# Smaller clears of two scratch tensors, and another order of the gated delta stage

**Profile.** How to read it: one execution, slowest core, us unless ns; L and a number is a source line. 1 busy time by engine, 2 the same in 40 slices (tenths; PEclk the granted TensorE clock), 3 DMA queues, 4 the chain that set the end, 5 groups by cost and what they waited for, 6 DMA issues and landing times.

```text
span 3088.1 us, 29529 instructions
## 1 busy us (share of the span) xinstructions
PE 2762.7 (89%) x11772; PEld 1558.2 (50%) x11772; DVE 971.5 (31%) x2237; ACT 391.1 (13%) x778; POOL 111.6 (4%) x207
## 2 busy tenths in 40 slices
PE   7698979999998799999948989966998999999998
PEld 3346555444434454545424656456884465444443
DVE  0146342111135521212262416475423214101003
ACT  1023120000000100000000412031110011000000
POOL 1000000000010000000011000101200000000000
PEclk9898989999999899999979985977878999999999
DMA  9420169999991389999946020003113231121220
GB/s 345 173 82 3 34 241 420 429 428 428 427 419 43 150 351 429 428 428 428 427 173 130 1 78 1 15 12 69 36 24 136 78 126 42 67 82 58 78 82 27
DMA packets 128207, 573.67 MB, mean 186 GB/s; under 512 B 26224, under 2 KB 48991, under 8 KB 103412
## 3 DMA queue, kind: packets, MB, share of 16 engines
q1 hardware_dynamic: 109552, 505.27, 41.0%
q0 software_dynamic: 13312, 47.48, 4.8%
q10 hardware_dynamic: 5252, 19.66, 1.6%
HBM read 525.42 MB, written 46.97 MB: 185 GB/s over the span
## 4 chain that ended last, share of the span: by engine, by line
PE 69%; DMA 11%; DVE 10%; another core or an unknown queue 3%; issue 3%; PEld 1%; ACT 1%; POOL 0%; SPq 0%; PEldq 0%; DVEq 0%; POOLq 0%; ACTq 0%
PE products L992 11%; PE products L211 10%; PE products L2531 10%; DMA ring<-in_expert_w_up_dram 8%; PE products L2627 7%; PE products L981 6%; PE products L1011 5%; PE products L163 3%; PE products L607 2%; PE products L2016 2%; PE products L431 2%; PE products L414 2%; PE products L2085 1%; DMA arena<-in_expert_w_down_dram 1%
## 5 line engine op out<-in xcount | busy, mean ns | idle before, releaser
L211 PE MATMUL products<-ring,xT 128*128 128x512 f32 (+3 forms) x960 | 371.9, 549 | 14.5 <-DVE arena L178 8.2
L2531 PE MATMUL products<-xT,ring 128*128 128x512 f32 x640 | 281.9, 602 | 3.7 <-issue 2.1
L211 PEld LDWEIGHTS products<-ring,xT 128*128 128x128 f32 x960 | 176.0, 195 | 207.8 <-issue 197.6
L992 PE MATMUL products<-ring,arena 128*64 128x512 f32 x1056 | 240.2, 594 | 36.0 <-issue 18.3
L981 PEld LDWEIGHTS products<-arena 128*128 128x128 f32 x2048 | 236.7, 195 | 39.5 <-issue 24.3
L981 PE MATMUL products<-arena 128*128 128x128 f32 x2048 | 242.8, 280 | 14.5 <-DVE arena L1356 14.5
L1011 PE MATMUL products<-arena 128*64 128x512 f32 x544 | 230.2, 602 | 0.0
L992 PE MATMUL products<-arena 128*64 128x512 f32 x992 | 227.3, 595 | 1.3 <-DVE arena L1391 1.3
L2627 PE MATMUL products<-ring,arena 128*128 128x512 f32 x512 | 221.8, 594 | 2.9 <-DVE arena L2653 2.4
L1011 PE MATMUL products<-ring,arena 128*64 128x512 f32 x480 | 215.8, 603 | 6.5 <-DMA arena<-in_expert_w_down_dram 6.5
L163 PE MATMUL products<-ident,arena 128*128 128x128 f32 (+1 forms) x676 | 103.5, 319 | 119.4 <-DVE arena L284 36.4
(11 more groups left out here) (417 smaller groups left out, 2724.6 us busy)
## 6 DMA issues: line engine op xcount, KB each, us to landing
ring<-in_expert_w_gate_dram SPq DMA_DIRECT2D x34, 2048.0 KB, 16.3
arena<-in_expert_w_down_dram SPq DMA_DIRECT2D x34, 2048.0 KB, 18.1
ring<-in_expert_w_up_dram SPq DMA_DIRECT2D x32, 2048.0 KB, 21.5
arena<-in_expert_w_up_dram SPq DMA_DIRECT2D x32, 2048.0 KB, 18.0
arena<-in_expert_w_gate_dram SPq DMA_DIRECT2D x30, 2048.0 KB, 13.6
ring<-in_expert_w_down_dram SPq DMA_DIRECT2D x30, 2048.0 KB, 13.8
ring<-in_w_ff_dram SPq DMA_DIRECT2D x16, 2048.0 KB, 8.0
expert_rows<-arena ACTq DMA_DIRECT2D x28, 512.0 KB
```

Of the source, the lines that this page charges most:

```text
L211: mm = E.eng.matmul(E.bank(n)[:, 0:width], xT[:, k, P * t:P * t + P], w[:, k, 0:width], start=(k == 0), stop=(k == KD - 1))
L992: out.append(E.eng.matmul(bank[SB * i:SB * i + SB, :], m.xsT[:, k, SB * u:SB * u + SB], w[:, k, :], start=(k == 0), stop=(k == KD - 1)))
L2531: mm = E.eng.matmul(E.bank(n)[:, 0:tokens], w[:, k, P * c:P * c + P], xT[:, k, :], start=(k == 0), stop=(k == KD - 1))
```

**Starting point.**

| what | us |
|---|---|
| median of three runs | 3093.49 (3093.23 to 3094.64) |
| the profiled execution, its own time | 3089.93 |
| its span | 3088.1 |
| TensorE busy in the span | 2762.7 (89%) |
| VectorE's wait for the clears, up to 146.5 us | 102.9 |
| slot rows, issue (at 36.0 us) to landing, 12,800 KB | 48.0 |
| block images, issue (at 37.4 us) to landing, 5,120 KB | 77.1 |
| expert rows, 4,864 KB, issued at | 56.7 |
| VectorE's rotary work of the first two parts | 146.7 to 163.3 |
| VectorE's wait for the first retention product of TensorE | 41.1 |
| delta stage, TensorE from the first level to the last output | 2108.4 to 2326.1 |
| `solve` of step 0 on VectorE, behind the evictions of keys and queries (2082.8 to 2087.8) | 2087.8 to 2096.9 |
| step 1: level 0, level 1, level 2, keep | 9.8, 8.0, 5.5, 2.8 |
| step 1: values, outputs, state | 10.7, 14.8, 2.8 |
| preparation of step 2 on TensorE, from 2142.3 us | 8.6 |

**Reference program.**

```python
def gdn_direction(q, k, v, g, beta):            # 6 heads, width 64, two directions
    ...
    gc = jnp.cumsum(g.reshape(b, h, nc, L), axis=-1)
    a = jnp.where(strict, jnp.einsum('bhnld,bhnsd->bhnls', kb, k) * lmask, 0.0)
    t = lax.linalg.triangular_solve(a + eye, jnp.broadcast_to(eye, a.shape),
                                    left_side=True, lower=True, unit_diagonal=True)
    u = jnp.einsum('bhnls,bhnse->bhnle', t, v * beta[..., None])
    wk = jnp.einsum('bhnls,bhnsd->bhnld', t, kb * jnp.exp(gc)[..., None])
    attn = jnp.where(incl, jnp.einsum('bhnld,bhnsd->bhnls', q, k) * lmask, 0.0)
    ...
    def step(state, xs):
        u_c, w_c, a_c, qd_c, ks_c, gl_c = xs
        v_new = u_c - jnp.einsum('bhld,bhde->bhle', w_c, state)
        o = jnp.einsum('bhld,bhde->bhle', qd_c, state) + jnp.einsum('bhls,bhse->bhle', a_c, v_new)
        state = state * jnp.exp(gl_c)[..., None, None] + jnp.einsum('bhld,bhle->bhde', ks_c, v_new)
        return state, o
```

**Modification.** Three things. The clear of the slot rows leaves out the first 2,048 rows, and that of the expert rows all above row 2,048; it goes over 128 partitions with 2 rows each instead of 76 with 16 each. The gather of expert rows names the first 2,048 rows as its source. In the delta stage, level 0 of step s+1 stands between values and outputs of step s, and levels 1 and 2 and keep of step s+1 behind the state of step s and the preparation of step s+2; `solve` of step 0 stands on VectorE ahead of the evictions of step 1's keys and queries instead of behind them.

```diff
--- before.py
+++ after.py
@@ -698,10 +698,9 @@
             even_part_out(E, i, t)
         if i == 0:
             s.wait_ge(K.rows_zero, 1)
-            per = 16
-            parts = (JOBS * SB - NO_ROW) // per
-            s.dma_start(K.ys_dram[NO_ROW:, :].rearrange("(p r) d -> p r d", r=per),
-                        m.zero[0:parts].unsqueeze(1).to_broadcast([parts, per, D])).then_inc(K.rows_stored, 16)
+            per = (NE * SB - NO_ROW) // P
+            s.dma_start(K.ys_dram[NO_ROW:NE * SB, :].rearrange("(p r) d -> p r d", r=per),
+                        m.zero.unsqueeze(1).to_broadcast([P, per, D])).then_inc(K.rows_stored, 16)
         if i == TURNED:
             copy_out(E, rope_out(m)[0:2 * RH])
             s.wait_ge(K.small_dve, 1)
@@ -1543,7 +1542,7 @@
         g.wait_ge(K.more_loaded[slot], 16 * PAIRS * (layer + 1))
     for t in range(T):
         for k in range(2):
-            g.indirect_dma_start(out=m.gathered[k][:, t, :], out_offset=None, in_=K.ys_dram,
+            g.indirect_dma_start(out=m.gathered[k][:, t, :], out_offset=None, in_=K.ys_dram[0:NE * SB, :],
                                  in_offset=bass.IndirectOffsetOnAxis(ap=m.low.bitcast(U32)[:, k, t:t + 1], axis=0)).then_inc(K.y_gathered[t], 16)
     g.wait_ge(K.more_used, 3 * PAIRS * (layer + 1) - 2)
     if layer == 0:
@@ -1590,8 +1589,8 @@
     g.wait_ge(K.rows_zero, 1)
     for r in range(RING):
         g.wait_ge(K.w_loaded[r], 16)
-    per = SLOTS // P
-    g.dma_start(K.xs_dram.rearrange("(p r) d -> p r d", r=per), m.zero.unsqueeze(1).to_broadcast([P, per, D])).then_inc(K.rows_cleared, 16)
+    per = (SLOTS - NE * SB) // P
+    g.dma_start(K.xs_dram[NE * SB:, :].rearrange("(p r) d -> p r d", r=per), m.zero.unsqueeze(1).to_broadcast([P, per, D])).then_inc(K.rows_cleared, 16)
     g.dma_start(K.image_dram.rearrange("r p d -> p r d"), m.zero.unsqueeze(1).to_broadcast([P, 10, D])).then_inc(K.images_cleared, 16)
     for _ in range(2):
         E.phase()
@@ -1990,13 +1989,21 @@
 
     intra = lambda step: [(what, step, 0) for what in ("gates", "keys", "queries")]
     yield from intra(0) + intra(1)
+    yield from [("level", 0, level) for level in range(LEVELS)]
+    yield "keep", 0, 0
     for step in range(T):
-        yield from [("level", step, level) for level in range(LEVELS)]
-        yield from [("keep", step, 0), ("values", step, 0), ("outputs", step, 0)]
-        if step < T - 1:
+        later = step + 1 < T
+        yield "values", step, 0
+        if later:
+            yield "level", step + 1, 0
+        yield "outputs", step, 0
+        if later:
             yield "state", step, 0
         if step + 2 < T:
             yield from intra(step + 2)
+        if later:
+            yield from [("level", step + 1, level) for level in range(1, LEVELS)]
+            yield "keep", step + 1, 0
 
 
 def halves(ap, level, odd):
@@ -2269,6 +2276,8 @@
             ins.then_inc(K.gd_operands, 1)
             v.wait_ge(K.gd_operands, step + 1)
         elif what == "keys":
+            if step == 1:
+                solve(E, 0)
             for gi, (dir, half) in enumerate(GROUPS):
                 n = E.take()
                 E.wait_filled(n)
@@ -2285,8 +2294,6 @@
             if step == 0:
                 for gi in range(4):
                     mask(0, gi)
-            if step == 1:
-                solve(E, 0)
         elif what == "level":
             E.n += 4
             k = step * LEVELS + level
```

**Outcome.** The edit saved 0.89% of the run time.

The changed kernel takes 3066.01 us (median, 3056.14 to 3077.21), the kernel before 3093.6 us (3088.84 to 3098.65): a ratio of 0.9911, 95% interval 0.9885 to 0.9937, which is 27.6 us less.

What follows compares the result with a forecast made beforehand. It took the start to be held by TensorE waiting for VectorE's rotary work behind the clears, and the delta stage by waits for inverses: 3093.5 - 38 (start) + 12 (delta stage) = 3067 us, range 3054 to 3078.

Steps and rivals of the forecast that it cites:

- 38 us gained at the start: TensorE's start: waits of 29.6 and 4.6 us for rotary work and about 4 us of half-clock turns go.
- 12 lost in the delta stage: Delta stage: about 22 us lost in waits for inverses and knock-on, against 5 from VectorE's inversion and 5 from outputs.
- the earlier inversion: Delta stage start: VectorE's first inversion goes ahead of 5 us of evictions, so TensorE's 29.65 us wait shrinks by 5.
- The step on the shape of the clear: Start: the 4,864 KB expert-row clear from 76 partitions seems to reach few DMA engines; 105 GB/s in the wait's last 40 us.
- The term for the clears' end: Start: at 390 GB/s the clears that stay should be down by about 90 us; VectorE had waited until 146.5.
- The rotary work of the first two parts: VectorE at the start: 16.6 us of work, ending near 107 us, before TensorE asks.
- new waits for the inverses: Delta stage, TensorE: two waits of 8 us and one of 3 for step 1; with some knock-on about 22 lost.
- the terms named for the second: Delta stage: TensorE asks for an inverse after 41 us, given as 8.6 + 2.6 + 9.8 + 5.5 + 2.8 + 10.7.
- The gain of 2.4 us per step: Delta stage: outputs lose their half-clock stretch in two steps, 2.4 us each after a colder first level; 5 us together.

**Why the prediction was right, and where it missed.**

The main cause of the shorter time is the smaller, 128-partition clear of the expert rows. Before, its 4,864 KB came from 76 partitions, and where it ran alone (130 to 140 us) it kept only about a quarter of the DMA engines at work (share 0.26, 105 GB/s). So VectorE's rotary work (rotating the queries and keys that TensorE then turns) could not begin before 146.5 us, and TensorE stood 34 us. With the expert rows' clear as the only edit (1,024 KB from 128 partitions), VectorE starts at 89.0 us, TensorE does not wait, its first retention product, the first one behind the start, comes at 184.9 us instead of 223.3, and the kernel takes 3049.8 us against 3096.8. That edit changes size and shape at once; the shape is tried alone below, the smaller size on few engines was not. The smaller clear of the slot rows as the only edit gave 3075.9 us, and adds nothing to the start once the other is made: the first retention product then comes at 184.6 us with both.

- The forecast was 3067 us (3054 to 3078), as 38 us gained at the start and 12 lost in the delta stage. Measured: 3066.0 us, with 39.0 us gained and 9.9 lost in the traces. Each part made alone bears this out: 3056.2 us with the clears only, 3108.5 us with the delta order and the earlier inversion only. That the sum comes within 1 us of the median is partly luck: the terms below miss by more, some in opposite directions, and six executions spread over 21 us.
- The step on the shape of the clear ("seems to reach few engines") held. With 64 partitions of 19 rows instead of 76 of 16, the same bytes and nothing else changed, the engines' share from 100 to 110 us went from 0.27 to 1.01, VectorE started at 123.4 us instead of 146.5, and the kernel took 3076.6 us, about half the gain. The Trainium skill, page "DMA: Bandwidth & Descriptors", section "Why a DMA increments its semaphore by 16 and not by 1", says that a DMA runs on the largest number of engines up to 16 that divides the outermost sizes of both its sides; that makes 4 of 16 for 76, and 16 for 64 and for 128. This case's traces agree: share 0.26 where the 76-partition clear ran alone, 1.01 to 1.02 with 64. The forecast read the quarter into all of the last 40 us of the wait; from 110 to 120 us the share was 0.71, behind an issue of weights.
- The term for the clears' end was mis-sized: 90 us was forecast, and VectorE started at 66.4. Its own figures give less: the 10,752 KB that stay, at 390 GB/s from 36 us on, are through near 64 us, an estimate without the weights between. The rotary work of the first two parts, forecast to end near 107 us, ended at 92.8, of which 9.7 us went in a wait for ScalarE. Neither cost anything, as TensorE asks at 125 us; that slack is also why the slot rows' 8,192 KB turned out to be worth nothing beside the expert rows.
- The delta stage (four steps of levels, values and outputs on TensorE, each step's levels needing the inverse of its blocks) was forecast with new waits for the inverses of 3, 8 and 8 us and measured with 3.1, 7.4 and 7.0. The reason given was that a step's inverse takes 49 us from the start of its preparation (store, gather, inversion on GpSimd, scatter, load) and that level 0, put ahead of the outputs, asks for it after 41; the terms named for the second add up to 40.0. In step 2 of the changed kernel the inverse took 47.1 us (2126.9 to 2174.0) and was asked for after 39.7. With the old order put back and all else kept, these three waits are absent and the stage is 13.7 us shorter (267.8 against 281.5). For the order the forecast came to 17 us: 22 lost in waits and what follows them, 5 gained by the outputs.
- The gain of 2.4 us per step from outputs at full clock behind a colder first level was mis-sized by half. In step 1 the outputs fell from 14.8 to 11.5 us; the level 0 ahead of them took 10.4 against 9.8, and level 1, which now follows the 2.6 us wait that level 0 followed before, 9.6 against 8.0: 1.1 us gained.
- The earlier inversion was forecast at 5 us. TensorE's wait shrank by 5.0 (29.65 to 24.69); with this as the only delta edit beside the smaller clears, 3.8 of it reach the end of the stage (271.6 to 267.8).

The rows of the changed kernel in step 1 show the clock's part. Windows: length, busy by engine, granted clock, DMA share, GB/s; values run through the first two and end at 2166.5 us, the wait lies between the second and third, level 0 is the third and fourth, outputs the last two:

```profile
2156.00:2161.00 5.00, 5.00 (x29) 4.05 (x29) 0.72 (x2) 0.37 (x1) 3.90 (x15) 1.00 0.00 0
2161.00:2166.00 5.00, 5.00 (x19) 4.04 (x19) 0.36 (x1) 0.00 (x0) 1.08 (x3) 0.57 0.38 39
2174.00:2179.00 5.00, 5.00 (x24) 5.00 (x25) 0.56 (x1) 1.47 (x3) 0.00 (x0) 0.52 0.00 2
2179.00:2184.00 5.00, 5.00 (x48) 5.00 (x46) 3.00 (x9) 0.49 (x1) 0.00 (x0) 1.00 0.02 3
2184.00:2189.00 5.00, 5.00 (x32) 4.12 (x31) 1.50 (x5) 0.00 (x0) 0.00 (x0) 1.00 0.00 0
2189.00:2196.00 7.00, 7.00 (x25) 5.70 (x25) 0.56 (x3) 0.00 (x0) 0.00 (x0) 0.50 0.00 0
```

The granted clock falls from 1.00 within the values (two levels, 2.4 and 1.2 GHz), is near 0.50 in the first half of level 0, full in its second half, and falls again within the outputs. So the outputs get their first part at full clock, where before they had none; the 7.4 us wait in front of level 0 takes more than that gives.

**What to carry to other kernels.**

Read the DMA share of a window together with what still runs in it: here the lone transfer at 0.26 of all engines was one whose shape kept it off most of them. 64 and 128 partitions kept all engines busy where 76 did not; but the same bytes from 64 partitions gave back only about half of what the smaller clear from 128 did, so look at shape and bytes both. When dependent work is moved forward to fill a gap, add up its producer's whole round trip first (here 47.1 us through DRAM and GpSimd against 39.7 us of other work): a step that had slack in the old order can become the wait of the new one. Two edits in one change can pull against each other; here the order of the delta stage gave back 13.7 of the 39 us.

**What was not expected of the hardware.**

With the expert rows' clear at its old size but from 64 partitions, the DMA engines were busy (share 1.02) at 300 to 319 GB/s from 60 to 80 us; with that clear made small, so that all clears came from 128 partitions, they moved 411 to 416 GB/s in the same stretch. No run separates the cause, as the number of partitions, the rows from each and the mix of clears differ. What was seen is that the block images, cleared beside it, landed 86.6 us after their issue, against 77.1 before and 52.2 with the expert rows' clear made small.

Executions of one kernel spread over 10 to 25 us, before and after alike. One place where this arises is the window attention, which no edit touched: from its first scores to the output projection the eight traces show 65.0, 70.6, 70.9, 76.3, 76.4, 76.6, 76.9 and 77.2 us. Windows of the changed kernel (76.4 us) and of the one with both smaller clears and the old delta stage (65.0 us), at the same distance from the stretch's start:

```profile
244.50:254.50 10.00, 10.00 (x35) 7.82 (x34) 3.56 (x10) 3.22 (x11) 0.00 (x0) 0.50 0.01 2
```

```profile
244.80:254.80 10.00, 10.00 (x65) 8.74 (x64) 6.14 (x15) 6.26 (x20) 0.00 (x0) 0.91 0.01 2
```

Both come out of a wait at a granted clock of 0.50; in one the full clock is back by here, in the other not, and TensorE starts 35 matmuls against 65. Why it came back later in one of them, no run shows. This is why a difference of 5 us, such as that of the earlier inversion, is read from its own stretch and not from the kernel's time.
